# The first two output tiles of a long layer program: from split halves to full fp32 products out of an own weight buffer

## The edit

The first body of the first product is computed in full fp32 from raw weights in a buffer of their own (`apart`, in the arena). x and the two tiles' weights are loaded in turn, a quarter of the k-tiles at a time, and the ring's four slots are loaded with the second body's weights from the start. VectorE squares x in pairs of k-tiles and adds the squares up to two tiles, so that TensorE needs two matmuls for the sum, after the first tile of the second body. ScalarE copies x times gain into a full fp32 operand and makes the high halves from it in groups of four; VectorE makes the low halves in groups of four. Variance, root and the scaling of the first body's sums come at the first tile of the second body. The mixers' first steps run ahead of the second body; VectorE holds one of them back.

```diff
 def multiply_full(core, pe, prod, operand):
     for k in range(KT):
-        if k % KG == 0:
+        if prod.apart is not None:
+            if k == HEAD or k and k % 4 == 0:
+                pe.wait_ge(core.start_loaded[k // 4], 32)
+        elif k % KG == 0:
             for t in range(2):
-                pe.wait_ge(core.full_loaded[2 * (k // KG) + t], 16 * (prod.full0 + 1))
+                pe.wait_ge(core.full_loaded[2 * (k // KG) + t], 16 * prod.full0)
...
-            last = core.nc.tensor.matmul(core.full_sums[:, t, 0:S], core.raw[:, u, k % KG * P:(k % KG + 1) * P], operand.full[:, k, :],
-                                         start=(k == 0), stop=(k == KT - 1))
+            w = core.raw[:, u, k % KG * P:(k % KG + 1) * P] if prod.apart is None else prod.apart[:, t, k, :]
+            last = core.nc.tensor.matmul(core.full_sums[:, t, 0:S], w, operand.full[:, k, :], start=(k == 0), stop=(k == KT - 1))
...
-def beside_product(core, eng, prod, split, following, take, beside):
+def beside_product(core, eng, prod, split, following, take, beside, held=0):
     per = prod.per_body
-    for i in range(prod.bodies):
+    for _ in range(per - held):
+        next(beside, None)
+    for i in range(1, prod.bodies):
...
                     take(i, t)
+                    for _ in range(held if (i, t) == (1, 0) else 0):
+                        next(beside, None)
...
 class Normed:                                   # def act, how == "loaded"
             for k in range(KT):
-                if k == HEAD:
-                    split_high(core, act, (16, 0), 0, KG, HEAD)
-                if k in (8, 12):
-                    split_high(core, act, (16, k // 4 - 1), k // 4 - 1, KG)
-                if k >= HEAD:
+                if k == HEAD or k and k % 4 == 0:
                     act.wait_ge(core.x_loaded[k // 4], 16)
-                high_part(core, act, k, core.x[:, k, :], self.g(k))
-                if k // 4 % 2:
-                    self.square(act, k, lambda sq, x: core.nc.scalar.activation(sq, x, ACT.Square))
-            split_high(core, act, (16, 3), 3, KG)
+                core.nc.scalar.activation(self.full[:, k, :], core.x[:, k, :], ACT.Copy, scale=self.g(k)).then_inc(core.full_ready, 1)
+                if k % 4 == 3:
+                    self.high_parts(act, k - 3)
+            for u in range(SLOTS):
+                split_high(core, act, (16, u), u, KG)
...                                              # def dve, how == "loaded"
-            for k in range(KT):
-                if k == HEAD:
-                    split_low(core, dve, (16, 0), 0, KG, HEAD)
-                if k >= HEAD:
+            for k in range(0, KT, 2):
+                if k == HEAD or k and k % 4 == 0:
                     dve.wait_ge(core.x_loaded[k // 4], 16)
-                if k // 4 % 2 == 0:
-                    self.square(dve, k, lambda sq, x: core.nc.vector.tensor_tensor(sq, x, x, ALU.mult))
-                low_part(core, dve, k, core.x[:, k, :], self.g(k), self.base)
-                if k == 7:
-                    split_low(core, dve, (16, 1), 1, KG)
-            for u in range(2, SLOTS):
+                core.nc.vector.tensor_tensor(self.x_squares[:, k:k + 2, :], core.x[:, k:k + 2, :], core.x[:, k:k + 2, :],
+                                             ALU.mult).then_inc(core.squared, 2)
+                if k == 6:
+                    dve.wait_ge(core.squared, self.squares0 + 8)
+                    self.add_squares(dve, 0, 4, 4)
+                    self.low_parts(dve, 0)
+                if k == 10:
+                    self.low_parts(dve, 4)
+            dve.wait_ge(core.squared, self.squares0 + KT)
+            self.add_squares(dve, 8, 12, 4)
+            self.low_parts(dve, 8)
+            self.add_squares(dve, 0, 8, 4, after=2)
+            self.low_parts(dve, 12)
+            self.add_squares(dve, 0, 2, 2, after=3)
+            for u in range(SLOTS):
                 split_low(core, dve, (16, u), u, KG)
...
 def w_in_stage(core, prod, mixers, out, following, zeros):
...                                              # vector: take
-            take_for_scaling(core, dve, prod, acc, i, t)
-            if (i, t) == (0, 0):
+            if (i, t) == (1, 0):
                 operand.scale.variance(dve)
                 operand.scale.refine(dve)
-                dve.wait_ge(core.rest_loaded, 48)
+                scale_full(core, dve, prod, operand.scale, mixers.tiles(0, 2))
+                dve.wait_ge(core.rest_loaded, 32)
+            take_for_scaling(core, dve, prod, acc, i, t)
             if (i, t) == (1, 0):
                 chains.append(rotary.angles(dve))
...                                              # tensor
-        for i in range(prod.bodies):
+        multiply_full(core, pe, prod, operand)
+        for _ in range(prod.per_body):
+            next(beside, None)
+        for i in range(1, prod.bodies):
             for t in range(len(prod.tiles)):
-                multiply(core, pe, prod, acc, i, t, operand.on(pe) if i == 0 else None, beside)
-                if (i, t) == (0, 0):
-                    pe.wait_ge(core.rest_loaded, 48)
+                multiply(core, pe, prod, acc, i, t, operand.on(pe) if i == 1 else None, beside)
+                if (i, t) == (1, 0):
+                    pe.wait_ge(core.rest_loaded, 32)
+                    operand.sum_squares(pe)
...
 def start_stage(core, first):                   # sync; HEAD = 2, SLOTS = 4
         sp.dma_start(core.vec[:, 0:16], core.d["vectors"][:, 0:16]).then_inc(core.first_loaded, 16)
-        sp.dma_start(core.raw[:, 0, 0:HEAD * P], first.source(0, t, 0, HEAD)).then_inc(core.first_loaded, 16)
         sp.dma_start(core.x[:, 0:HEAD, :], core.d["x"][:, 0:HEAD, :]).then_inc(core.first_loaded, 16)
-        sp.dma_start(core.const[:, ones:rest], core.d["consts"][:, ones:rest]).then_inc(core.first_loaded, 16)
-        sp.dma_start(core.raw[:, 0, HEAD * P:nk * P], first.source(0, t, HEAD, nk - HEAD)).then_inc(core.loaded[0], 16)
-        load_x(0, HEAD, 4)
-        for u in range(1, 4):
-            load_x(u, 0, 4)
-            load_chunk(core, sp, first, 0, u)
+        for t in range(2):
+            sp.dma_start(*weights(t, 0, HEAD)).then_inc(core.first_loaded, 16)
+        for g in range(KT // 4):
+            lo = 0 if g else HEAD
+            load_x(g, lo, 4)
+            for t in range(2):
+                sp.dma_start(*weights(t, 4 * g + lo, 4 * g + 4)).then_inc(core.start_loaded[g], 16)
+        for u in range(SLOTS):
+            load_chunk(core, sp, first, 1, u)
```

More of the change, by code:

```diff
@@ L73, with __init__ @@
 class Product:
-    def __init__(self, bodies, tiles, source, first=None, parts=None, woven=False, full=False):
-        self.bodies, self.tiles, self.source, self.full = bodies, tiles, source, full
+    def __init__(self, bodies, tiles, source, first=None, parts=None, woven=False, full=False, apart=None):
+        self.bodies, self.tiles, self.source, self.full, self.apart = bodies, tiles, source, full, apart
         self.first, self.parts = first or [0] * len(tiles), parts
@@ L176, in __init__ @@
         self.loaded = [self.sem(f"weights_loaded{s}") for s in range(SLOTS)]
+        self.start_loaded = [self.sem(f"start_loaded{g}") for g in range(KT // 4)]
         self.x_loaded = [self.sem(f"x_loaded{g}") for g in range(KT // 4)]
@@ L206, in __init__ @@
         self.pairs = 0
-        self.halves = 1
+        self.halves = 0
         self.parts = 0
@@ L276, in stream @@
     ahead = -(-2 * SLOTS // per)
-    if prod.full:
+    if prod.full and prod.apart is None:
         for u in range(per):
@@ L438, in multiply @@
     for u, (_, k0, nk) in own:
-        headed = isinstance(i, int) and prod.chunk0 + i + u == 0
-        if not headed:
-            pe.wait_ge(core.low_ready, i * prod.per_body + (prod.chunk0 + u + 1))
+        pe.wait_ge(core.low_ready, i * prod.per_body + (prod.chunk0 + u + 1))
         for pair in range(0, nk, 2):
-            if headed and pair == HEAD:
-                pe.wait_ge(core.low_ready, 1)
             (multiply_joined if joined else multiply_pair)(core, prod, acc, t, u, pair, k0, before)
@@ L737, with __init__ @@
 class Normed:
-    def __init__(self, core, gain, how, y=None, y_gain=None, squares=None):
+    def __init__(self, core, gain, how, y=None, y_gain=None, squares=None, full=None):
         self.core, self.gain, self.how, self.y, self.y_gain, self.x_squares = core, gain, how, y, y_gain, squares
@@ L751, in __init__ @@
             self.scale.of_tiles(core.squares, squares)
+            self.full = full
         self.base, self.xs, self.ys = core.parts, core.xs, core.ys
@@ L835, in sum_squares @@
         last.then_inc(core.squares_used, KT)
[L837 to L843, removed]
     def dve(self, dve):
@@ L865, in dve @@
             self.y_scale.ready(dve)
-            dve.wait_ge(core.y_gained, (KT - 1) * (self.prod.full0 + 1))
+            dve.wait_ge(core.y_gained, (KT - 1) * (self.ys // KT + 1))
```

(59 more changed lines are left out.)

## The computation

```python
def rms_norm(x, w):
    xf = x.astype(jnp.float32)
    y = xf * lax.rsqrt(jnp.mean(xf * xf, axis=-1, keepdims=True) + EPS)
    return (y * w.astype(jnp.float32)).astype(x.dtype)

h = rms_norm(x, pre_mix_norm[l])
p = h @ w_in[l].astype(h.dtype)          # 2048 -> 44 tiles of 128 (and 8 gates)
(q, k, v, z, b_gdn, a_gdn, lru_x, lru_gate, sgu_uv, sc_b, sc_c, sc_h) = _split(p, IN_SIZES)
# ... four mixers, w_out, an FFN with a conv, then a second layer
```

## Baseline

| | |
|---|---|
| time, median of 3 | 3392.77 us (3392.51 to 3393.24) |
| the profiled execution: its time, its span | 3396.99 us, 3395.2 us |
| TensorE matmul busy | 3367.4 us (99% of the span) |
| VectorE, ScalarE, GpSimd busy | 2238.6, 1751.1, 536.6 us |
| chain that ended last, TensorE's share | 95% |
| first 10 us: TensorE, VectorE, ScalarE busy | 3.33, 3.32, 4.31 us |

### Its profile

One profiled execution on the slowest core, in us unless ns is written; L12 is line 12 of the kernel. 1 busy time (PEld: TensorE's weight loads), 2 busy tenths in 40 slices (PEclk: granted clock), 3 DMA queues, 4 the chain that ended last, 5 costly groups with the idle time before them and its releaser, 6 DMA issues.

```text
span 3395.2 us, 59384 instructions
## 1 busy us (share of the span) xinstructions
PE 3367.4 (99%) x19758; PEld 2938.1 (87%) x19758; DVE 2238.6 (66%) x2885; ACT 1751.1 (52%) x2601; POOL 536.6 (16%) x504
## 2 busy tenths in 40 slices
PE   9999999999999999999999999999999999999999
PEld 7888888888888888888888888888888888888888
DVE  7868587777744565555555599856687655556544
ACT  5445565555544454454444455544466544554433
POOL 1204111111100011111100066611100111111000
PEclk9999999999999999999999999999999999999999
DMA  6534545555566555555565655545566555555665
GB/s 211 162 101 152 186 160 190 189 186 186 188 189 185 185 170 187 191 186 187 186 192 183 219 173 181 185 154 162 167 194 197 187 186 191 188 188 187 185 193 172
DMA packets 175604, 616.21 MB, mean 181 GB/s; under 512 B 20864, under 2 KB 21408, under 8 KB 175136
## 3 DMA queue, kind: packets, MB, share of 16 engines
q1 hardware_dynamic: 175088, 609.84, 56.1%
q10 hardware_dynamic: 432, 5.24, 0.4%
HBM read 610.81 MB, written 4.19 MB: 181 GB/s over the span
## 4 chain that ended last, share of the span: by engine, by line
PE 95%; DVE 2%; issue 1%; ACT 1%; DMA 0%; POOL 0%; DVEq 0%; SPq 0%; POOLq 0%; ACTq 0%
PE acc L460 60%; PE acc L463 30%; PE ps_wide L384 1%; DVE weights_low L309 1%; PE acc L475 1%; PE ps_wide L2485 0%; PE ps_narrow L2509 0%; ACT weights_high L302 0%; PE acc L478 0%; DVE halves_memory L561 0%; PE ps_wide L1635 0%; DMA weights_raw<-in_w_diff_branch 0%; DVE halves_memory L2968 0%; PE ps_wide L1584 0%; PE ps_scale L2890 0%
## 5 line engine op out<-in xcount | busy, mean ns | idle before, releaser
L460 PE MATMUL acc<-moving_halves,weights_high 128*128 128x512 f32 x6336 | 2008.7, 398 | 1.7 <-DVE x_T L2778 1.7
L309 DVE TENSOR_TENSOR weights_low<-weights_raw,weights_high 128x1024 fp32r<-128x1024 f32 (+2 forms) x1176 | 1438.4, 1236 | 739.9 <-ACT weights_high L302 738.5
L302 ACT ACTIVATE weights_high<-weights_raw 128x1024 fp32r<-128x1024 f32 (+2 forms) x1176 | 1211.8, 1032 | 786.3 <-PE acc L463 765.3
L463 PEld LDWEIGHTS acc<-moving_halves,weights_low 128*128 128x128 f32 x6336 | 1190.5, 188 | 281.0
L463 PE MATMUL acc<-moving_halves,weights_low 128*128 128x256 f32 x6336 | 1247.2, 278 | 0.0
L460 PEld LDWEIGHTS acc<-moving_halves,weights_high 128*128 128x128 f32 x6336 | 968.9, 189 | 13.0 <-issue 9.9
L460 PE MATMUL acc<-gated_halves,weights_high 128*128 128x512 f32 x2024 | 635.7, 395 | 0.0
L555 ACT ACTIVATE cross_products<-acc 128x256 f32<-128x256 f32 x505 | 193.1, 382 | 692.2 <-PE acc L463 692.1
L463 PEld LDWEIGHTS acc<-gated_halves,weights_low 128*128 128x128 f32 x2024 | 380.2, 188 | 89.8
L578 POOL TENSOR_TENSOR stage_scratch<-unscaled,token_scale 128x256 f32<-128x256 f32 x260 | 214.6, 825 | 1299.3 <-DVE unscaled L561 815.2
L463 PE MATMUL acc<-gated_halves,weights_low 128*128 128x256 f32 x2024 | 397.9, 278 | 0.0
(11 more groups left out here) (375 smaller groups left out, 1991.8 us busy)
## 6 DMA issues: line engine op xcount, KB each, us to landing
weights_raw<-in_w_in SPq DMA_DIRECT2D x271, 512.0 KB, 3.9
weights_raw<-in_ffn_up SPq DMA_DIRECT2D x176, 512.0 KB, 4.4
weights_raw<-in_ffn_w_gate SPq DMA_DIRECT2D x176, 512.0 KB, 4.1
weights_raw<-in_ffn_w_up SPq DMA_DIRECT2D x176, 512.0 KB, 4.8
weights_raw<-in_ffn_w_down SPq DMA_DIRECT2D x160, 512.0 KB, 3.8
weights_raw<-in_ffn_down SPq DMA_DIRECT2D x80, 512.0 KB, 3.7
weights_raw<-in_w_out SPq DMA_DIRECT2D x64, 512.0 KB, 4.3
weights_raw<-in_ffn_w_down SPq DMA_DIRECT2D x32, 256.0 KB, 2.7
```

The lines of the kernel that those rows point to most:

```text
L302: core.nc.scalar.activation(core.high[:, slot, k0:nk, :].rearrange("p a b -> p (a b)"), core.raw[:, slot, k0 * P:nk * P], ACT.Copy).then_i ...
L309: core.nc.vector.tensor_tensor(core.low[:, slot, k0:nk, :].rearrange("p a b -> p (a b)"), core.raw[:, slot, k0 * P:nk * P], core.high[:, s ...
L460: core.nc.tensor.matmul(acc[:, t % 2, :, :], core.high[:, u % SLOTS, k, :], parts[:, prod.first[t] + k0 + k, :, :], start=(k0 + k == 0), s ...
L463: core.last = core.nc.tensor.matmul(acc[:, t % 2, 0, :], core.low[:, u % SLOTS, k, :], parts[:, prod.first[t] + k0 + k, 0, :], start=False ...
```

## On the chip

About level: a run takes 0.13% more time than it did.

| | before | changed |
|---|---|---|
| median | 3392.87 us | 3397.41 us |
| ratio to before | | 1.0013, 95% interval 1.0007 to 1.0018 |
| profiled execution: its time, its span | 3396.99, 3395.2 us | 3398.06, 3396.2 us |
| first matmul of the program | 6.26 us | 7.50 us |
| first matmul of the second body | 27.95 us | 24.13 us |

The changed kernel is slower by 0.13%, some 4.5 us: not the gain near 4 us that was forecast, and above the range. The two profiled executions differ by only 1.0 us: that of before was on the slow side of its kernel, 4.1 us above its median and at a granted clock of 0.953 against 0.997, and its lead shrank little by little, from 3.6 us near 105 us to 1.0 at the end. So the marks in the early stretch are the better guide: what was gained by 24 us was lost by 55.

The account below looks back on a forecast made before the run. TensorE was taken to bound the start: 5.6 + 14.3 + 2.0 + 0.9 = 22.8 us against 27.95, a gain near 5 us, less 1 us for waits. Predicted 3388.8 us, range 3385.6 to 3392.6.

Parts of the forecast that it names:

- TensorE's work in the first body falls: First body, TensorE: 32 full fp32 matmuls at 0.447 us, 14.3 us, plus about 2 us kept for slow first matmuls.
- The first matmul comes at 5.6 us: Program start: TensorE's first matmul no longer waits for two VectorE steps, so it starts at 5.6 us, against 6.26 before.
- The sum of squares shrinks to 0.9 us: TensorE's sum of squares: sixteen matmuls become two, costing 0.9 us.
- Loads keep up: Early loads: x and both tiles, 4 MB, are in near 15 us, before their last quarter is used near 18.
- I take 1 us back for such waits: After the last quarter: 1 us set against waits on VectorE's squares, low halves, splits, variance, scaling and angles.
- The other side: Second body: VectorE falls some 9 us behind the ring, outweighing the gain, about 3397 us; a slower result had chance 0.04.

## Afterwards

### Why the prediction was wrong

The main cause of the slower time is one wait of TensorE on VectorE in the third body, 3.91 us, ending at 44.48 us, with 1.5 us of slow matmuls behind it. VectorE reaches the weight split that TensorE needs there only at 43.22 us, because the change puts the scale chain and the scaling of the full sums (33.55 to 36.67 us, 3.1 us) in front of the rotary angles, all between the sum of the second body's first tile and that split. With 3.5 us of the angles left out, and all else as in the changed kernel, the wait was 0.40 us, no slow matmuls followed, and the kernel took 3392.04 us, against 3397.41 with them and 3392.87 before the change (3393.68 as timed beside that run). That shows too much VectorE work in this place to be the cause; no run took the scale chain itself out of it.

Point by point:

- *TensorE's work in the first body falls, 32 full matmuls at 0.447 us plus about 2 us of slow start.* Right: 16.3 was summed, 16.6 us measured, and the second body began at 24.13 instead of 27.95 us. That gain of 3.8 us is real, but the sum had put the second body at 21.9, a gain of 6.0.
- *The first matmul comes at 5.6 us.* Wrong by 1.9 us: 7.50. The forecast subtracted two VectorE steps and overlooked ScalarE's table load. Before, it was released at 0.96 us and hidden under the loads; ScalarE's second wait (on free slots, which TensorE's sequencer signals) is gone with the change; that signal released the load in the trace of before, and the load now follows the data, 1.28 us from 5.55 us on. The data also came later: ScalarE's first activation started at 4.82 us before, and now the data were there at 5.55. But with the table loaded early the kernel still took 3397.22 us: TensorE began at 6.46, and then stood 1.18 us before the second body for VectorE's first low half of the weights. The forecast had that split near 22.2 us, when TensorE was to want it; in the changed kernel it began at 22.80 and was ready at 24.0. So the miss of the first matmul alone didn't set the time. The Trainium skill, "ScalarE: Activation LUTs", section "What ACT_TABLE_LOAD costs", gives about 1283 ns for the load and about 1380 ns of drain with it; the trace agrees on the first (1.28 us) and shows no drain here, the next activation starting 1.30 us after the load began.
- *The sum of squares shrinks to 0.9 us.* Right: 29.89 to 30.57, 0.7 us.
- *Loads keep up.* Right for x and the first weights: no wait inside the full body, though the last of them landed at 16.9 us and not near 15. Missed: SyncE issues in the order of its program, and the mixers' small loads stand there behind a ring load that waits for the first low half of the weights. That half came at 24.0 us instead of about 9.5, so those loads went out from 24.4 us on, and VectorE idled 4.0 us between 27.4 and 32.9 us waiting for what they, and the ring load before them, bring. With the small loads issued first the two waits fell from 4.7 to 3.1 us, and the first gate matmul, behind the third body, came 0.6 us earlier. By these marks it is the smaller share; the median fell further, to 3394.60 us, with an interval that takes in both kernels.
- *"I take 1 us back for such waits."* This is the step that failed. It names VectorE's variance, scaling and angles "in one go" and sets 1 us against the waits that they bring; the waits measured 0.78 and 3.91 us, and the slow matmuls cost 1.5 more, 6.2 in all. The sum that was not made: before, the angles alone ended 0.3 us ahead of the need (split done at 41.84, used at 42.15 us). So each us more on VectorE in that place could only come out as a wait. From the end of the second body's first tile to the end of the split VectorE took 14.5 us instead of 8.3, and TensorE, with the sum of squares and the first short wait in between, wanted it after 10.7. Of the 8.6 us between the forecast and the measured median, 5.2 are this step and 2.2 the second body's later start.
- *The other side: VectorE falls some 9 us behind the ring in the second body, about 3397 us.* The mechanism was right, and the forecast's range, up to 3392.6 us, left it out. That the time was met is partly luck: the waits and slow matmuls cost 6.2 us and not 9, and the gain that they outweighed was 3.8 and not 5. VectorE's 92% from 20 to 30 us was read, but taken as a share of time and not as the absence of slack.

The account at the first gate matmul, which follows the third body: 3.8 us gained at the second body; then 0.7 for the sum, 0.8 and 3.9 of waits, 1.5 of slow pace; with some 0.8 us of small change this makes the 3.8 us by which the mark came later (54.81 against 50.97). The medians differ by 4.5; the rest is not settled. In the two traces a part of it lies far behind the change: the full fp32 body of a later stage, behind the same wait of 4.4 to 4.5 us, took 16.70 us with the change and 16.21 without.

### What to carry to other kernels

Before work is moved on an engine, find the next thing on it that another engine waits for, and measure how long before the need it is done today; a busy share says nothing of that margin, and here it was 0.3 us. A saving on the bounding engine moves every later need forward as well, so the helpers lose slack twice: by the new work and by the earlier need. When a start is rearranged, look at what rode along for free under the old waits, such as a table load or small loads behind a gated one.

### What the runs showed of the hardware

After the wait of 3.91 us the granted clock was 0.83 in the window from 40 to 50 us, and after the one of 3.11 us (small loads first) 0.66: part of that time at 1.2 instead of 2.4 GHz, pairs of k-tiles taking up to 1.45 us instead of 0.70. With the small loads first, the table load early and the additions of squares late, all together, waits of 1.73 and 2.37 us gave 0.86 (30 to 40 us) and 0.80 (40 to 50 us). After waits of 1.33 and 0.40 us, with the angles cut, it was 1.00 throughout. So a wait of 3.1 to 3.9 us here cost 1.5 to about 2.5 us more than its length, and the length didn't decide how much: about 1.5 us after 3.91 us (three slow pairs), about 2.5 after 3.11 with the small loads first (four slow pairs), and as much after 3.94 with the table load early and the additions of squares late. The same shows in a later stage, where a full fp32 body follows a wait of about 4.5 us in every one of these kernels: it took 15.74 us with the angles cut and with the small loads first, 16.70 in the changed kernel and 17.07 with the table load early.

Loads that move ahead in the queue push others back. In the changed kernel SyncE issued the third body's first chunk of weights at 24.05 us, and it landed at 27.99, 3.9 us later. With the small loads first it was issued at 24.02 and landed at 28.71; with the table load early and the additions of squares late as well, it was issued at 22.59 and still landed only at 29.45, 6.9 us later. Both times it came just behind the last of the small loads, which landed at 27.47 and 27.89. The Trainium skill, "DMA: Bandwidth & Descriptors", section "Queues, rings and completion order", says that each DMA engine consumes its descriptors in ring order; the traces agree as far as these two landings go.
